# Two-block transformer kernel on one core: high-weight passes of a group of strips first, low-weight passes after them

## The chip, the cores and the metric

The kernel runs on one core of a Trainium2 chip. The metric is the device time of one execution in microseconds; less is better. A time is given as the median of several executions, and one further execution was taken with the hardware profiler on; all profile rows below are from that one.

## The reference

Two transformer blocks follow each other on 256 tokens of width 1024, all in fp32. The first has a differential attention and a neighbourhood attention, merged by gates; the second has a latent attention (`mla`) and a gated linear attention (`gla`). Each ends with a gated feed-forward network of width 2816. Nearly all of the arithmetic is products of the 256 x K activations with weight matrices:

```python
proj = rmsnorm(x, pre_mix_w) @ w_in                       # first block, 1024 -> 5120
merged = g_a * (y_a @ w_branch_a) + g_b * (y_b @ w_branch_b)
x = x + rmsnorm(merged @ w_out, post_mix_w)
f = (silu(h @ w_gate) * (h @ w_up)) @ w_down              # h = rmsnorm(x, pre_ffn_w)
x = x + rmsnorm(f, post_ffn_w)
z = rmsnorm(x, ln_mix) @ w_in_2                           # second block
h = x + (sigmoid(gate_a) * y_a + sigmoid(gate_b) * y_b) @ w_out_2
out = rmsnorm(h + ffn(rmsnorm(h, ln_ffn)), final_norm)
```

## The kernel before

**Split products.** Every fp32 operand of a product is split into a high and a low part. A product of a 128-token tile `t` (there are two) with a strip `kt` of 128 weight rows is three passes: high activations by high weights, low activations by high weights, high activations by low weights. A pass is one matmul for each of the two column pieces of the strip (512 columns each in most stages). The results add up in PSUM (`acc`, two banks for each token tile). The order within a strip is high-high, low-high, high-low; where the activations of a stage have just been normalised (`out`, `up0`, `gla_og`, `out2`, `up20`), strip 0 has its low-high pass last, because that one waits for the low half of the activations (`late_low`).

**Strips and the ring.** The 249 weight units (a unit is a strip of 1024 columns or two narrow ones) go through a ring of nine slots. SyncE issues the DMA of unit u when unit u-9 has been used for the last time (`slot_free`, line 522). ScalarE then makes the high part (`weights_high`, line 587), VectorE subtracts it from the raw weights to make the low part (`weights_low`, lines 1171 and 1174). Only the first token tile waits for them (`high_ready`, `low_ready`); the last pass of a strip for the second token tile signals `weights_used`.

**Order.** `timeline()` writes one list of steps, and every engine walks it in order. In most stages strips go in groups: in `run(name, [4, 4])` four strips for tile 0, the same four for tile 1, then the next four. `gla_og` is one group of 8, `down` has groups 4, 4, 4, 5, 5, `v_a_q_b` groups of 2, `gla_qkv`, the branches and `mla_o` of 4. The attention stages (`k_b_v_b`, `gate_a`, `gate_b`, `latent`, `gate_a2`, `uq`, `ukv`, `gate_b2`, `gla_o`) have groups of one strip. Other steps stand between strips: `norm_turn` turns the activations of the next product on TensorE (line 880), and `{(0, 2): ...}` puts it right behind strip 2 of tile 0. `take` is the work of ScalarE, VectorE and GpSimd on a finished tile, and signals that `acc` is free.

**When weights are split.** ScalarE and VectorE split a unit at the place in the list that its due time gives: 3 product times ahead of its first use, not sooner than 2.8 after the slot was released (`free`), at the latest 2 ahead. One product time (three passes of 1024 columns) is the unit of that clock.

Of the kernel before, what the change touches and what calls it, by code (L numbers as in the profile page):

```python
# [32 lines left out]
TOKS = SEQ // P  # L33
# [20 lines left out]
RING = 9  # L54
# [93 lines left out]
def timeline(last=None):  # L148
# [3 lines left out]
    out = []  # L152

    def do(*step):
        return ("do",) + step

    def mm(name, group, tasks=(), lead=0, every=1):


        n = SC[name][2]  # L160
        items = [("mm", name, t, kt, None) for g in range(0, n, group) for t in range(TOKS)
                 for kt in range(g, min(g + group, n))]
        left = list(tasks)
        for i, it in enumerate(items):
            out.append(it)
            if it[3] == n - 1:
                out.append(("take", name, it[2]))
            if left and i >= lead and (i - lead) % every == 0:
                out.extend(left.pop(0))
        for rest in left:  # L170
            out.extend(rest)

    def run(name, sizes, after={}, halves=False):

        first, n = 0, SC[name][2]
        for size in sizes:
            for t in range(TOKS):
                kts = range(first, first + size)
                if halves and t == TOKS - 1 and first + size == n:
                    for b in range(2):  # L180
                        out.extend(("mm", name, t, kt, b) for kt in kts)
                        out.append(("take_half", name, t, b))
                    continue
                for kt in kts:
                    out.append(("mm", name, t, kt, None))
                    out.extend(after.get((t, kt), ()))
# [95 lines left out]
def program(nc, known, last, ins, out):  # L282
# [6 lines left out]
    with ctx:  # L289
# [153 lines left out]
        for st in steps:  # L443
            when.append(clock)
            if st[0] == "mm":
                u = unit_of(st[1], st[3])
                need.setdefault(u, clock)
                clock += width_of(st[1]) / 1024 * (1.0 if st[4] is None else 0.5)
                free[u] = clock
        due = [0.0] * n_units  # L450
# [405 lines left out]
        def _(pe):  # L856
# [35 lines left out]

            def product(name, t, kt, half_):
                u = unit_of(name, kt)
# [23 lines left out]
                sl = slice(t * P, (t + 1) * P)  # L918
                if late_low and name != "qk_a":

                    passes = ((xh, hi), (xh, lo), (xl, hi))
                else:
                    passes = ((xh, hi), (xl, hi), (xh, lo))
                for n, (lhs, w) in enumerate(passes):
                    if t == 0 and w is lo:

                        pe.wait_ge(*at("low_ready", (u, kt)))
                    if late_low and lhs is xl:
                        pe.wait_ge(*at(*late_low))
                    for b, (_, _, width, d) in enumerate(pieces):  # L930
                        if half_ in (None, b):
                            i = nc.tensor.matmul(acc[:, 2 * t + b, 0:width], lhs[:, k0, sl],  # L932
                                                 w[:, u % RING, base + d:base + d + width],
                                                 start=(kt == 0 and n == 0), stop=(kt == kts - 1 and n == 2))
                if half_ == 0:
                    if kt == kts - 1:
                        i.then_inc(*tick("mm_done", (name, t, 0)))
                elif kt == kts - 1:
                    i.then_inc(*tick("mm_done", (name, t)))
                    if name in ("gate_a", "gate_b"):  # L940
                        acc_reader[t] = [("vec", ("gate_sum", name, t))]
                    elif name in ("out2", "down2"):
                        acc_reader[t] = [("residual", (name, t, 1))]
                    else:
                        acc_reader[t] = [(s, (name, t)) for s in ACC_READ.get(name, ("acc_vec",))]
                elif t == TOKS - 1 and last_strip(name, kt):
                    i.then_inc(*tick("weights_used", u))

# [842 lines left out]
```

## Time and profile before

| what | value |
|---|---|
| median of 3 runs | 832.0 us (825.95 to 832.68) |
| profiled execution, whole | 833.18 us |
| its span, first to last instruction | 831.1 us |
| TensorE (PE) busy | 788.9 us, 95% |
| matmuls, each with a weight load of its own | 4019 |
| VectorE (DVE), ScalarE (ACT), GpSimd (POOL) busy | 486.6, 399.0, 95.4 us |
| mean granted TensorE clock | 0.982 |

The time of the profiled execution is its span and 2.1 us around it. A wait stands in square brackets behind the instruction that it held up, with what ended it.

### The profile page before, as it was taken

How to read it: one execution, taken by the hardware profiler on the slowest of the kernel's cores; microseconds unless marked ns; L12 is line 12 of the kernel's file. 1: busy time of each engine (PE TensorE's matmuls, PEld its weight loads, DVE VectorE, ACT ScalarE, POOL GpSimd, SP SyncE). 2: the span in 40 equal slices, each digit the busy share in tenths (PEclk: the TensorE clock that was granted, in tenths of full speed). 3: DMA queues.
4: the chain of work that ended last, by engine and by line, in shares of the span. 5: the costliest groups of instructions: out<-in, count | busy, mean ns of one | idle time of the engine just before them, and what ended most of it. 6: DMA issues, size and time to landing. Idle time of an engine off the chain costs nothing.

```text
span 831.1 us, 10478 instructions
## 1 busy us (share of the span) xinstructions
PE 788.9 (95%) x4019; PEld 653.1 (79%) x4019; DVE 486.6 (59%) x677; ACT 399.0 (48%) x574; POOL 95.4 (11%) x149
## 2 busy tenths in 40 slices
PE   8989898899999999999999879899899999999996
PEld 6878776678878888988887767777788888889885
DVE  5576744367666566664454577744485655657533
ACT  6355654453545445544353624546454544454431
POOL 1880000000120000000011242130001100000000
PEclk9999899999999999999999969999999999999999
DMA  8864252235655565655464615523335655555531
GB/s 301 269 218 150 78 175 77 84 118 203 205 175 176 186 203 173 194 166 175 130 219 127 206 51 146 154 80 123 90 125 190 204 188 171 179 175 200 203 127 50
DMA packets 55072, 134.34 MB, mean 162 GB/s; under 512 B 6839, under 2 KB 12142, under 8 KB 55022
## 3 DMA queue, kind: packets, MB, share of 16 engines
q1 hardware_dynamic: 54512, 132.34, 49.3%
q10 hardware_dynamic: 510, 1.33, 0.5%
q8 instruction: 32, 0.52, 0.3%
q14 instruction: 18, 0.15, 0.1%
HBM read 132.60 MB, written 1.05 MB: 161 GB/s over the span
## 4 chain that ended last, share of the span: by engine, by line
PE 78%; ACT 8%; DVE 7%; issue 4%; DMA 1%; POOL 1%; SPq 0%; ACTq 0%; DVEq 0%; POOLq 0%
PE acc L932 70%; PE aux L880 4%; ACT weights_high L587 3%; DVE weights_low L1174 2%; PE aux L1027 2%; ACT probs L741 1%; DMA weights_raw<-in_w_in_dram 1%; DVE probs L1391 1%; PE aux L995 1%; ACT probs_T L754 1%; PE aux L1006 1%; PE aux L1099 1%; DVE gates L1244 0%; POOL stats L1591 0%; DVE level_decay L1473 0%
## 5 line engine op out<-in xcount | busy, mean ns | idle before, releaser
L1174 DVE SCALAR_TENSOR_TENSOR weights_low<-weights_raw,gain_columns,weights_high 128x1024 fp32r<-128x1024 f32 (+4 forms) x189 | 229.5, 1250 | 58.6 <-ACT weights_high L587 58.4
L932 PE MATMUL acc<-weights_high,h_high 128*128 128x512 f32 (+4 forms) x768 | 237.2, 390 | 10.5 <-DVE k_rope L1300 3.3
L932 PE MATMUL acc<-weights_low,h_high 128*128 128x512 f32 (+4 forms) x768 | 229.2, 380 | 1.4 <-DVE weights_low L1174 1.2
L932 PE MATMUL acc<-weights_high,h_low 128*128 128x512 f32 (+4 forms) x768 | 229.9, 381 | 0.0
L587 ACT ACTIVATE weights_high<-weights_raw,gain_columns 128x1024 fp32r<-128x1024 f32 (+4 forms) x189 | 194.8, 1073 | 12.1 <-DMA weights_raw<-in_w_in_dram 10.2
L932 PEld LDWEIGHTS acc<-weights_low,h_high 128*128 128x128 f32 x768 | 142.1, 191 | 30.3 <-DVE weights_low L1174 2.9
L932 PEld LDWEIGHTS acc<-weights_high,h_high 128*128 128x128 f32 x768 | 137.6, 192 | 35.2 <-DVE k_rope L1300 3.6
L932 PEld LDWEIGHTS acc<-weights_high,h_low 128*128 128x128 f32 x768 | 142.2, 191 | 27.9 <-DVE h_low L1193 0.4
L1171 DVE TENSOR_TENSOR weights_low<-weights_raw,weights_high 128x1024 fp32r<-128x1024 f32 x68 | 81.0, 1220 | 38.3 <-ACT weights_high L587 38.2
L587 ACT ACTIVATE weights_high<-weights_raw 128x1024 fp32r<-128x1024 f32 x68 | 69.2, 1055 | 45.0 <-DMA weights_raw<-in_ffn_w_down_dram 20.9
L1590 POOL TENSOR_SCALAR stats<-stats 128x1 f32<-128x1 f32 (+1 forms) x17 | 7.2, 426 | 640.9 <-ACT row L600 299.1
L932 PE MATMUL acc<-weights_high,y_high 128*128 128x512 f32 (+1 forms) x148 | 46.9, 398 | 2.1 <-ACT gates_a L631 1.1
L643 ACT ACTIVATE silu_tmp<-acc,stats 128x512 f32<-128x512 f32 (+1 forms) x24 | 15.6, 650 | 65.0 <-PE acc L932 65.0
L932 PE MATMUL acc<-weights_low,y_high 128*128 128x512 f32 (+1 forms) x148 | 45.2, 386 | 0.1
L932 PE MATMUL acc<-weights_high,y_low 128*128 128x512 f32 (+1 forms) x148 | 45.1, 386 | 0.0
L741 ACT ACTIVATE probs<-probs,stats 128x256 f32<-128x256 f32 (+1 forms) x48 | 23.2, 483 | 45.0 <-DVE stats L1391 44.9
L1284 DVE SCALAR_TENSOR_TENSOR silu_tmp<-silu_tmp,acc 128x512 f32<-128x512 f32 (+1 forms) x24 | 15.4, 643 | 49.9 <-ACT silu_tmp L643 49.9
L1193 DVE SCALAR_TENSOR_TENSOR y_low<-aux,y_high 128x512 fp32r<-128x512 f32 (+1 forms) x20 | 12.8, 650 | 45.5 <-ACT y_high L595 45.5
L932 PE MATMUL acc<-weights_high,f_high 128*128 128x512 f32 x112 | 36.1, 396 | 0.0
L932 PE MATMUL acc<-weights_low,f_high 128*128 128x512 f32 x112 | 36.0, 395 | 0.0
L932 PE MATMUL acc<-weights_high,f_low 128*128 128x512 f32 x112 | 36.0, 395 | 0.0
L595 ACT ACTIVATE y_high<-aux 128x512 fp32r<-128x512 f32 (+1 forms) x20 | 11.1, 565 | 48.5 <-PE aux L880 48.5
(232 smaller groups left out, 733.9 us busy)
## 6 DMA issues: line engine op xcount, KB each, us to landing
weights_raw<-in_w_in_dram SPq DMA_DIRECT2D x64, 512.0 KB, 4.4
weights_raw<-in_w_down_dram SPq DMA_DIRECT2D x22, 512.0 KB, 4.6
weights_raw<-in_ffn_w_down_dram SPq DMA_DIRECT2D x22, 512.0 KB, 4.3
weights_raw<-in_w_gate_dram SPq DMA_DIRECT2D x40, 256.0 KB, 3.4
weights_raw<-in_w_up_dram SPq DMA_DIRECT2D x40, 256.0 KB, 4.1
weights_raw<-in_ffn_w_gate_dram SPq DMA_DIRECT2D x40, 256.0 KB, 3.4
weights_raw<-in_ffn_w_up_dram SPq DMA_DIRECT2D x40, 256.0 KB, 4.0
weights_raw<-in_w_out_dram SPq DMA_DIRECT2D x16, 512.0 KB, 3.6
```

The source lines that it names most:

```text
L587: nc.scalar.activation(hi[:, u % RING, d:d + w], raw[:, u % RING, d:d + w], ACT.Copy, scale=1.0 if g is None else gcol[:, g:g + 1])\
L595: nc.scalar.activation(dst[0][:, kt0:kt0 + n, t * P:(t + 1) * P], aux[bank][:, 0:n * P].rearrange("p (k s) -> p k s", k=n), ACT.Copy, scal ...
L643: nc.scalar.activation(fe[:, t, 0:w], a0[:, 0:w], ACT.Tanh, scale=stat(("half", (tag, t))))\
L741: j = nc.scalar.activation(T[:, i % 2, hb * 256:hb * 256 + n], T[:, i % 2, hb * 256:hb * 256 + n], ACT.Exp, scale=-1.0, bias=stat(("min", ...
L754: nc.scalar.activation(probs_T[kind][:, i % 2, 0:w * 256].rearrange("p (h n) -> p h n", h=w)[:, :, 0:n], aux[2][:, 0:w * 256].rearrange("p ...
L880: i = nc.tensor.transpose(aux[bank][0:w, n * P:(n + 1) * P], src, ident[:, :])
L932: i = nc.tensor.matmul(acc[:, 2 * t + b, 0:width], lhs[:, k0, sl], w[:, u % RING, base + d:base + d + width], start=(kt == 0 and n == 0), ...
L1027: m = nc.tensor.matmul(aux[3][:, c], probs_T[kind][:, i % 2, hb * 256 + kt * P:hb * 256 + (kt + 1) * P], v[:, kt, c], start=(kt == 0), sto ...
L1171: i = nc.vector.tensor_tensor(lo[:, u % RING, c], raw[:, u % RING, c], hi[:, u % RING, c].bitcast(F32), ALU.subtract)
L1174: i = nc.vector.scalar_tensor_tensor(lo[:, u % RING, c], raw[:, u % RING, c], gcol[:, g:g + 1], hi[:, u % RING, c].bitcast(F32), ALU.mult, ...
L1193: nc.vector.scalar_tensor_tensor(dst[1][:, kt0:kt0 + n, s], aux[bank][:, 0:n * P].rearrange("p (k s) -> p k s", k=n), scale, dst[0][:, kt0 ...
L1284: then(nc.vector.scalar_tensor_tensor(e, e, 1.0, a0[:, 0:w], ALU.add, ALU.mult))
```

## The change

In each group of strips of a token tile, all passes with the high weights run first (high-high and low-high of strip 0, of strip 1, and so on), and then the passes with the low weights of all strips of the group. `mm` items carry the strips whose low passes follow (`lows`: the whole group behind its last strip, none behind the others). Work that stands between strips in the list keeps its place in the list. The low-high pass of strip 0 is now always second. `weights_used` of a strip is signalled by its low pass, and the planner's `free` follows that. Where a group is one strip, the order is as before.

```diff
+    def lows(kt, group):
+        return tuple(group) if kt == group[-1] else ()
...
                 for kt in kts:
-                    out.append(("mm", name, t, kt, None))
+                    out.append(("mm", name, t, kt, None, lows(kt, kts)))
                     out.extend(after.get((t, kt), ()))
...
-                free[u] = clock
+                for k in st[5]:
+                    free[unit_of(st[1], k)] = clock
...
-                if late_low and name != "qk_a":
-                    passes = ((xh, hi), (xh, lo), (xl, hi))
-                else:
-                    passes = ((xh, hi), (xl, hi), (xh, lo))
-                for n, (lhs, w) in enumerate(passes):
-                    if t == 0 and w is lo:
-                        pe.wait_ge(*at("low_ready", (u, kt)))
-                    if late_low and lhs is xl:
-                        pe.wait_ge(*at(*late_low))
...
+                run_pass(xh, k0, hi, u, base, kt == 0, False)
+                if late_low:
+                    pe.wait_ge(*at(*late_low))
+                run_pass(xl, k0, hi, u, base, False, False)
+                for k in lows:
+                    v = unit_of(name, k)
+                    if t == 0:
+                        pe.wait_ge(*at("low_ready", (v, k)))
+                    (yh, _), k1 = operand(name, k)
+                    i = run_pass(yh, k1, lo, v, (k % PER.get(name, 1)) * width_of(name), False, k == kts - 1)
...
+                    elif t == TOKS - 1 and last_strip(name, k):
+                        i.then_inc(*tick("weights_used", v))
```

## Rows read from the trace of the kernel before

**Rows 1.** The page's costliest groups: busy, mean ns, idle time before, its releaser.

```profile
L932 PE MATMUL acc<-weights_low,h_high 128*128 128x512 f32 (+4 forms) x768 | 229.2, 380 | 1.4 <-DVE weights_low L1174 1.2
```

**Rows 2.** Timeline of PE, `up1`: start, duration (us), engine and line, what, count.

```profile
249.31 0.71 PE L932 MATMUL acc<-weights_high,h_high 128*128 128x512 f32 x2
249.86 0.62 PE L932 MATMUL acc<-weights_high,h_low 128*128 128x512 f32 x2
250.32 0.63 PE L932 MATMUL acc<-weights_low,h_high 128*128 128x512 f32 x2
```

**Rows 3.** Timelines of ACT and PE, `qk_a`, strips 3 and 4, then tile 1.

```profile
12.14 2.44 ACT L587 ACTIVATE weights_high<-weights_raw,gain_columns 128x1024 fp32r<-128x1024 f32 x2 [1.47 <-DMA weights_raw<-in_w_in_dram]
...
15.24 0.61 PE L932 MATMUL acc<-weights_high,h_high 128*128 128x512 f32 x2
```

**Rows 4.** Timeline of PE, `v_a_q_b`, strip 7 of tile 0.

```profile
54.41 1.22 PE L932 MATMUL acc<-weights_high,h_high 128*128 128x512 f32 x2 [2.47 <-ACT weights_high L587]
```

**Rows 5.** Timeline of PE, `branch_a`, strip 3 of tile 0, then tile 1.

```profile
182.75 0.73 PE L932 MATMUL acc<-weights_high,y_high 128*128 128x512 f32 x2 [0.21 <-ACT weights_high L587]
...
184.64 0.62 PE L932 MATMUL acc<-weights_high,y_high 128*128 128x512 f32 x2
```

**Rows 6.** Timelines of DVE and PE, `out`: merged rows of tile 1, strip 3.

```profile
204.47 1.29 DVE L1262 TENSOR_TENSOR row<-row,gates 128x512 f32<-128x512 f32 x2
...
206.78 0.72 PE L932 MATMUL acc<-weights_high,h_high 128*128 128x512 f32 x2
```

**Rows 7.** Timelines of DVE and PE, end of `out` and start of `up0`.

```profile
221.86 1.41 DVE L1274 SCALAR_TENSOR_TENSOR x<-row,stats,x 128x512 f32<-128x512 f32 x2
...
229.28 1.41 DVE L1274 SCALAR_TENSOR_TENSOR x<-row,stats,x 128x512 f32<-128x512 f32 x2 [0.92 <-POOL stats L1591]
...
223.24 1.03 PE L880 MATMUL aux<-ident,x 128*128 128x128 f32 x8
...
232.63 0.62 PE L932 MATMUL acc<-weights_high,h_high 128*128 128x512 f32 x2
```

**Rows 8.** Timelines of SP, ACT and PE, `gla_og` tile 1 and `gla_qkv` tile 0.

```profile
424.82 2.37 SPq L522 DMA_DIRECT2D weights_raw<-in_w_in_dram  x3
...
429.05 1.15 ACT L587 ACTIVATE weights_high<-weights_raw,gain_columns 128x1024 fp32r<-128x1024 f32 x1 [4.39 <-DMA weights_raw<-in_w_in_dram]
431.30 1.15 ACT L587 ACTIVATE weights_high<-weights_raw,gain_columns 128x1024 fp32r<-128x1024 f32 x1 [1.10 <-DMA weights_raw<-in_w_in_dram]
432.97 1.15 ACT L587 ACTIVATE weights_high<-weights_raw,gain_columns 128x1024 fp32r<-128x1024 f32 x1 [0.51 <-DMA weights_raw<-in_w_in_dram]
...
434.18 0.68 ACT L656 ACTIVATE silu_og<-acc,stats 128x512 f32<-128x512 f32 x1
...
423.62 0.48 PE L932 MATMUL acc<-weights_high,h_high 128*128 128x512 f32 x2
...
431.78 0.70 PE L932 MATMUL acc<-weights_high,h_high 128*128 128x512 f32 x2
...
436.90 0.73 PE L932 MATMUL acc<-weights_low,h_high 128*128 128x512 f32 x2 [1.24 <-DVE weights_low L1174]
```

**Rows 9.** Timeline of ACT, `down`, a strip behind a strip that also waited.

```profile
376.74 1.06 ACT L587 ACTIVATE weights_high<-weights_raw 128x1024 fp32r<-128x1024 f32 x1 [0.19 <-DMA weights_raw<-in_w_down_dram]
```

**Rows 10.** Timeline of PE, `latent`, strip 0 of tile 1.

```profile
458.64 0.54 PE L932 MATMUL acc<-weights_high,h_high 128*128 128x384 f32 x2 [0.87 <-DVE gla_v L1236]
```

**Rows 11.** Timelines of DVE and PE, `out2`: merged rows of tile 1, strip 3.

```profile
616.00 1.29 DVE L1262 TENSOR_TENSOR row<-row,gates_a 128x512 f32<-128x512 f32 x2
...
618.27 0.71 PE L932 MATMUL acc<-weights_high,h_high 128*128 128x512 f32 x2
```

**Rows 12.** Timeline of ACT, `up1`, strips 3 and 4.

```profile
250.65 2.19 ACT L587 ACTIVATE weights_high<-weights_raw,gain_columns 128x1024 fp32r<-128x1024 f32 x2
```

**Rows 13.** Windows: us, busy (count) PE, PEld, DVE, ACT, POOL, PEclk, DMA share, GB/s.

```profile
54.20:57.60 3.40, 3.19 (x8) 2.52 (x9) 2.71 (x3) 1.43 (x3) 3.00 (x7) 0.50 0.58 236
...
151.90:158.40 6.50, 3.74 (x24) 3.32 (x24) 2.87 (x7) 1.72 (x6) 0.00 (x0) 1.00 0.25 81
```

More of the change, by code:

```diff
@@ L155, in do @@
         return ("do",) + step
+    def lows(kt, group):
+        return tuple(group) if kt == group[-1] else ()
     def mm(name, group, tasks=(), lead=0, every=1):
         n = SC[name][2]
-        items = [("mm", name, t, kt, None) for g in range(0, n, group) for t in range(TOKS)
-                 for kt in range(g, min(g + group, n))]
+        items = [("mm", name, t, kt, None, lows(kt, range(g, min(g + group, n)))) for g in range(0, n, group)
+                 for t in range(TOKS) for kt in range(g, min(g + group, n))]
         left = list(tasks)
@@ L180, in run @@
                     for b in range(2):
-                        out.extend(("mm", name, t, kt, b) for kt in kts)
+                        out.extend(("mm", name, t, kt, b, lows(kt, kts)) for kt in kts)
                         out.append(("take_half", name, t, b))
@@ L891, in _, with product @@
             NORMED = ("mix", "merged", "ffn", "mix2", "merged2", "ffn2")
-            def product(name, t, kt, half_):
+            def product(name, t, kt, half_, lows):
                 u = unit_of(name, kt)
@@ L918, in product, with run_pass @@
                 sl = slice(t * P, (t + 1) * P)
-                if late_low and name != "qk_a":
-                    passes = ((xh, hi), (xh, lo), (xl, hi))
-                else:
-                    passes = ((xh, hi), (xl, hi), (xh, lo))
-                for n, (lhs, w) in enumerate(passes):
-                    if t == 0 and w is lo:
-                        pe.wait_ge(*at("low_ready", (u, kt)))
-                    if late_low and lhs is xl:
-                        pe.wait_ge(*at(*late_low))
+                def run_pass(lhs, k, w, unit, at_column, first, last):
@@ L930, in product @@
                     for b, (_, _, width, d) in enumerate(pieces):
                         if half_ in (None, b):
[L932 to L947, printed above, removed]
+                            m = nc.tensor.matmul(acc[:, 2 * t + b, 0:width], lhs[:, k, sl],
+                                                 w[:, unit % RING, at_column + d:at_column + d + width],
+                                                 start=first, stop=last)
@@ new lines, in run_pass @@
+                    return m
+                run_pass(xh, k0, hi, u, base, kt == 0, False)
[8 more added lines that the diff above has]
+                    i = run_pass(yh, k1, lo, v, (k % PER.get(name, 1)) * width_of(name), False, k == kts - 1)
+                    if half_ == 0:
+                        if k == kts - 1:
+                            i.then_inc(*tick("mm_done", (name, t, 0)))
+                    elif k == kts - 1:
+                        i.then_inc(*tick("mm_done", (name, t)))
+                        if name in ("gate_a", "gate_b"):
+                            acc_reader[t] = [("vec", ("gate_sum", name, t))]
+                        elif name in ("out2", "down2"):
+                            acc_reader[t] = [("residual", (name, t, 1))]
+                        else:
+                            acc_reader[t] = [(s, (name, t)) for s in ACC_READ.get(name, ("acc_vec",))]
+                    elif t == TOKS - 1 and last_strip(name, k):
+                        i.then_inc(*tick("weights_used", v))
```

## The prediction

> **What bounds the kernel now.** I read the busy times first, then the groups of matmuls with the idle time ahead of them, then the timelines of the stages whose order changes. TensorE is busy 788.9 of 831.1 us (the table), in 4019 matmuls that the change neither adds to nor takes from. Its passes follow each other at 0.46 us (249.86 to 250.32), 0.55 for the first one after other work [rows 2]; a strip of one tile is three of them, 1.4 us. What the change can take away at most is the idle time ahead of the low passes: 1.4 us in all over 768 matmuls, 1.2 of it one wait for VectorE [rows 1, 8]. So the gain is bounded by little, and the question is what else an order of passes moves. Two things: the time at which a strip's high part, or a turn of activations between two strips, is wanted; and the time at which its slot in the ring comes free.
>
> **What it moves, in passes.** Take a group of four on tile 0. Strip 3 was wanted after 9 passes, and is now wanted after 6. Three passes of 0.46 us, 1.4 us, must be slack there, or the wait appears; and behind the wait there now stand 6 passes where there were 3. So where strip 3, or the turn right ahead of it, was already only just in time, the end of the group slips by up to three passes. The low parts are wanted later, or at the same pass for the last strip, so VectorE's splitting has more room everywhere. A slot was released after passes 15, 18, 21 and 24 of the group's 24, and now after 21 to 24. The next strip in that slot is used some 29 passes later (13 us), where a transfer takes 4.2 us [rows 8] and the split 1.15: in plain groups of four the ring hides this. In the attention stages the groups have one strip, and nothing moves but by what came before them.
>
> **The change part by part**, against the profiled execution (833.18 us: the span and 2.1).
>
> *Start, `qk_a`.* ScalarE gets strip 3 by DMA at 12.14 and has its high part 1.15 later, at 13.3 [rows 3, 8]. Before, three passes followed it and tile 1 began at 15.24. Now six do: 13.35 + 0.55 + 5 x 0.46 = 16.2. That is +0.95 us. The waits for low parts of strips 0 and 1, some 0.2 us, fall away ahead of that wait and so bring nothing.
>
> *`v_a_q_b`, strip 7.* TensorE waits 2.47 us for its high part, until 54.41 [rows 4]; ScalarE is held by its table work for the rotary angles, which hangs on an earlier turn, so it isn't late or early by the change. One pass more (low weights of strip 6) now stands behind the wait: +0.46, or 0.9 if it runs in the stretch at half clock that follows [rows 13]. I take 0.46, since that stretch ends at the same place.
>
> *`branch_a`, strip 3.* Its high part comes at 182.7, and held TensorE up by 0.21 us [rows 5]. Wanted 1.4 us earlier, it holds it up by 1.75, with six passes behind: 182.75 + 2.85 = 185.6 where tile 1 began at 184.64, +0.95.
>
> *`out`, turn of the merged rows.* It stands behind strip 2. The rows of tile 1 are ready at 204.47 + 1.29 = 205.76, the last four transposes end at 206.2, strip 3 began at 206.78 [rows 6]; it could now begin at 205.4 and is held until 206.2. Six passes end at 209.05, three ended at 208.25: +0.8. `out2` has the same: ready 617.29, strip 3 at 617.75 for 618.27, end 620.6 for 619.74 [rows 11], +0.85.
>
> *`out` into `up0`.* The turn of tile 0 stood at 223.24; it now comes to TensorE at 221.86, just when VectorE begins the two halves of x that it needs, which end at 222.6 and 223.3 [rows 7]. It ends at 223.7, six passes follow, and `out` ends at 226.55 for 225.5, +1.05. The turn of tile 1 then waits for x of tile 1, which ended at 230.7 [rows 7], 5.2 us behind the end of `out`. If all of that chain slips along, tile 1 of `up0` begins 2.4 late instead of at 232.63; if the 0.92 that VectorE stood behind GpSimd and what the square sum stood behind on ScalarE fall away, 1.1. I take 1.2, since both stood behind the turn of tile 0, which slips by less than `out` does.
>
> *`gla_og` and `gla_qkv`.* Here the group is 8 of 9 slots, the ring's worst case. Tile 1 of `gla_og` runs 24 passes from 423.62 to 431.78, 0.34 each. Before, slot 0 was free after three of them and SyncE issued the next load at 424.82; strips 1 to 3 of `gla_qkv` landed at 429.05, 431.30 and 432.97 [rows 8]. Now the first release comes after 17 passes, at 429.4, and eight come 0.34 apart. With the same 4.2 us and the same gaps, the strips land at 433.8, 436.05 and 437.7. TensorE wants strip 1 at 432.7. ScalarE adds 1.2 to each, and the planner now places strip 3's split behind the gate of `gla_og` (0.7 [rows 8]), which stands behind strip 2's: 436.05 + 1.2 + 0.7 + 1.2 = 439.15, and six passes end at 442.0, for 438.84 before (436.90 and four passes [rows 8]). That is +3.2. The lower bound is the closest that two landings come in these rows: in `down` ScalarE works 1.06 and waits 0.19 for the next, 1.25 apart [rows 9]. Then strip 2 is there before ScalarE has done with strip 1, strip 3's part is ready at 433.8 + 3 x 1.2 + 0.7 = 438.1, and the six passes end at 441.0: +2.1. I take 2.3, as eight issues in a row keep the queue full. The wait of 1.24 for the low part [rows 8] is already inside: it goes, and a longer one comes ahead of it.
>
> That is the place to weigh a rule. The rows give 4.2 us to the first landing and 2.25 and 1.67 to the next [rows 8]. The Trainium skill, DMA: Bandwidth & Descriptors, section Anatomy of one DMA — SWDGE (gpsimd) path, fits 2.0 us and the bytes at 436 GB/s for a transfer issued by GpSimd; ours are issued by SyncE. By that, 512 KB is 3.2 us (an estimate from that page) and 1.2 between transfers in a queue, and the sum would be about 1 us less. The measured gaps differ from it, and the sum goes by them.
>
> *Behind it, `latent`.* The turn that starts the decay chain comes three passes earlier in its group, so VectorE should reach the values of tile 1 earlier, and the wait of 0.87 [rows 10] mostly goes: -0.8, bounded by 0 and -0.9.
>
> *The feed-forward stages* (eight full ones a price could repeat in). In `up1` the group starts at 249.31; strip 3 was used at 253.5 and is now wanted six passes on, at 249.31 + 2.85 = 252.15. ScalarE has it at 250.65 + 1.15 = 251.8 [rows 2, 12]. 0.3 us is left, and ScalarE starts from the end of the same stage as TensorE does: no cost, but no cover for more. `down` loses its slack of one strip (the last, released four strips later) without using it up, by the same counting.
>
> **Sum:** 0.95 + 0.46 + 0.95 + 0.8 + 1.2 + 2.3 - 0.8 + 0.85 = 6.7. The bounds give 6 to 10. The new wait of some 2 us and two shorter ones in `gla_qkv` are like the one of 2.47 that was followed by 3.4 us at a granted clock of 0.50, which is 1.2 GHz [rows 4, 13]; but a stretch that begins with 3 us of hardly any TensorE work, at 151.9, kept 1.00 throughout [rows 13]. Half speed costs up to 1.7 us there; I add half of that, 0.85. So +7.6, 840.8 for the profiled execution. That one lay 1.2 above the median, so against the median: **839.5 us**. A measurement of this kernel can tell about 1% (8 us) from no change; the forecast lies just under it.
>
> **The rivals.** *Swallowed*: the first three terms (2.4 us) lie ahead of or in the attention part, whose chains have waits of their own. If some of these hang on transfers or GpSimd rather than on TensorE's last turn, the delay is taken up there. Against it: the waits seen there hang on ScalarE or VectorE work that TensorE released. Without these terms and the clock's: 836. *Not slower, by the clock*: the mean granted clock is 0.982, so 0.018 x 831 = 15 us of clock are lost, in stretches like the one of 3.4 us [rows 13] that cost up to 1.7 each. Shifted waits could let some of them go: from four fewer (6.8 us) on, the time is 832 or below; five give 831. For it: runs of one kernel differ by 6.7 us. Against: nothing in the new order shortens the long waits of the attention parts. *The feed-forward margin breaks*: if ScalarE's split of strip 3 comes later than the 0.3 us allow, each of eight stages pays; 0.7 us late costs 0.4 x 8 = 3.2 and decides from there on, which gives 843. *More half speed*: each larger new wait (1.75 in `branch_a`, 1.0 at `up0`, 2 in `gla_qkv`) is followed by a stretch like that of [rows 13], at 1.7 each: 838.7 + 5.1 = 844. By the rows, one wait was and one was not. The Trainium skill, Perfetto Trace Analysis, section Matmul Optimizations, says that matmuls should run back-to-back in batches, since the engine scales its power by use; by that rule alone this rival would be the forecast. That the change doesn't do what it says is no case of its own: where it does nothing, in groups of one strip, nothing is in the sum.
>
> **How the numbers follow.** Forecast (836.5 to 843): 0.52. Swallowed (833.5 to 836.5): 0.15. Not slower (under 833.5): 0.12. Feed-forward margin: 0.09. More half speed: 0.12. The range takes in the bounds of the sum and leaves out most of the third case and the top of the last two: 833 to 845. Slower by over 1% is above 840.3: 0.4 of the forecast and nearly all of the last two, 0.41. Faster by over 1% would need eight stretches at half speed to vanish or more than all waits for low parts: 0.03. Within 1%: 0.56.
>
> **What would show it.** Right: TensorE waiting for `weights_high` at strip 3 of `qk_a` and `branch_a` (near 1.8 us) and at strips 1 to 3 of `gla_qkv`; for the turned rows at `out`, `up0` and `out2`, with six passes behind each; no wait for `weights_low` there; the first load of `gla_qkv` issued 5 us later against `gla_og`. Wrong: TensorE's busy time lower by more than the clock's share, which would mean that passes cost something else in the new order; waits at strip 3 of every `up` stage; or a decay chain that starts earlier and shortens the waits of the gated attention by more than 0.9.

## The result

| | before | after |
|---|---|---|
| median | 829.23 us, 20 runs (825.57 to 836.59) | 834.54 us, 20 runs (828.2 to 839.05) |
| profiled execution | 833.18 us, span 831.1 | 830.46 us, span 828.4 |
| its mean granted TensorE clock | 0.982 | 0.993 |
| TensorE busy in it | 788.9 us | 783.4 us |

The ratio is 1.0056, with a 95% interval of 1.003 to 1.0083: the change makes the kernel slower by half a per cent, some 4.6 us. The forecast of 839.5 had the sign right and lay 7.5 us above the median known then. By the prediction's own bound of 1% this is still no change, though the interval leaves out 1.

**Two profiled executions that point the other way.** The span of after is shorter by 2.7 us, though its median is longer. The windows show why. Two stretches at half clock of the kernel before are at full clock in the profile of after (columns as in [rows 13]):

```profile
95.20:102.00 6.80, 5.89 (x17) 4.95 (x18) 4.59 (x14) 3.17 (x8) 1.23 (x2) 0.50 0.01 3
129.30:132.70 3.40, 3.02 (x10) 2.57 (x11) 1.27 (x2) 1.87 (x3) 0.00 (x0) 0.50 0.00 0
```

and after:

```profile
95.20:102.00 6.80, 4.89 (x28) 4.26 (x29) 5.31 (x15) 4.68 (x12) 1.23 (x2) 1.00 0.21 64
129.30:132.70 3.40, 3.40 (x20) 2.92 (x18) 3.02 (x3) 0.94 (x1) 0.00 (x0) 1.00 0.15 16
```

From the last strip of `k_b_v_b`, which starts 0.98 later than before (91.66 for 90.68), to `branch_a`, which starts 3.16 sooner (175.01 for 178.17), the chain gains 4.1 us. Whether that is the change's doing is a question for the experiments; so the two spans can't be subtracted, and stages are compared one by one, each by the difference of two starts in its own timeline.

**Stage by stage.** `qk_a`, strip 3 of tile 0, on PE (this view: start, duration in us, engine and line, what, count, wait). Its high part comes at 13.3, as reckoned; four low passes (x8) now stand behind the two high ones, and tile 1 begins 2.88 behind the strip (16.17 less 13.29), where it was 1.49 (15.24 less 13.75) in [rows 3]'s kernel. Then `v_a_q_b`, strip 7, with a wait like that of [rows 4]; and `branch_a`, where the 0.21 of [rows 5] has become 1.55:

```profile
13.29 0.73 PE L929 MATMUL acc<-weights_high,h_high 128*128 128x512 f32 x2 [0.54 <-ACT weights_high L592]
13.86 0.63 PE L929 MATMUL acc<-weights_high,h_low 128*128 128x512 f32 x2
14.33 2.00 PE L929 MATMUL acc<-weights_low,h_high 128*128 128x512 f32 x8
16.17 0.61 PE L929 MATMUL acc<-weights_high,h_high 128*128 128x512 f32 x2
...
54.83 1.08 PE L929 MATMUL acc<-weights_high,h_high 128*128 128x512 f32 x2 [2.31 <-ACT weights_high L592]
...
179.59 0.73 PE L929 MATMUL acc<-weights_high,y_high 128*128 128x512 f32 x2 [1.55 <-ACT weights_high L592]
180.16 0.62 PE L929 MATMUL acc<-weights_high,y_low 128*128 128x512 f32 x2
180.62 1.99 PE L929 MATMUL acc<-weights_low,y_high 128*128 128x512 f32 x8
182.45 0.61 PE L929 MATMUL acc<-weights_high,y_high 128*128 128x512 f32 x2
```

`out`: the merged rows of tile 1 on DVE, then their turn and strip 3 on PE (against [rows 6]). The turn of 202.42 waits for nothing: the rows (201.15, two of them in 1.29) are just done.

```profile
198.52 1.22 DVE L1180 TENSOR_TENSOR weights_low<-weights_raw,weights_high 128x1024 fp32r<-128x1024 f32 x1
199.89 1.22 DVE L1267 SCALAR_TENSOR_TENSOR gates<-gates,acc 128x1024 f32<-128x1024 f32 x1 [0.15 <-PE acc L929]
201.15 1.29 DVE L1271 TENSOR_TENSOR row<-row,gates 128x512 f32<-128x512 f32 x2
...
202.42 1.03 PE L885 MATMUL aux<-ident,row 128*128 128x128 f32 x8
203.21 0.72 PE L929 MATMUL acc<-weights_high,h_high 128*128 128x512 f32 x2
```

`out` into `up0` (against [rows 7]): both turns of x now wait 0.63 us, and tile 1 of `up0` begins at 231.81.

```profile
227.09 1.42 DVE L1283 SCALAR_TENSOR_TENSOR x<-row,stats,x 128x512 f32<-128x512 f32 x2
...
220.45 1.32 PE L885 MATMUL aux<-ident,x 128*128 128x128 f32 x8 [0.63 <-DVE x L1283]
...
227.89 1.32 PE L885 MATMUL aux<-ident,x 128*128 128x128 f32 x8 [0.63 <-DVE x L1283]
...
231.81 0.62 PE L929 MATMUL acc<-weights_high,h_high 128*128 128x512 f32 x2
```

`gla_og` into `gla_qkv` (against [rows 8]): SyncE issues the first of the eight loads at 428.83, 5.96 behind the start of tile 1 of `gla_og` (422.87) where it was 1.20. ScalarE idles 8.55 us for it, does two strips, then the gate of `gla_og` (L661), then strip 3; TensorE waits 1.47 and 0.94. In `latent` the wait of [rows 10] is gone.

```profile
428.83 4.20 SPq L527 DMA_DIRECT2D weights_raw<-in_w_in_dram  x8
...
432.46 2.41 ACT L592 ACTIVATE weights_high<-weights_raw,gain_columns 128x1024 fp32r<-128x1024 f32 x2 [8.55 <-DMA weights_raw<-in_w_in_dram]
...
434.93 0.68 ACT L661 ACTIVATE silu_og<-acc,stats 128x512 f32<-128x512 f32 x1
435.86 3.67 ACT L592 ACTIVATE weights_high<-weights_raw,gain_columns 128x1024 fp32r<-128x1024 f32 x3 [0.25 <-DMA weights_raw<-in_w_in_dram]
...
433.66 0.74 PE L929 MATMUL acc<-weights_high,h_high 128*128 128x512 f32 x2 [1.47 <-ACT weights_high L592]
...
437.06 0.73 PE L929 MATMUL acc<-weights_high,h_high 128*128 128x512 f32 x2 [0.94 <-ACT weights_high L592]
...
439.93 0.61 PE L929 MATMUL acc<-weights_high,h_high 128*128 128x512 f32 x2
...
458.87 0.54 PE L929 MATMUL acc<-weights_high,h_high 128*128 128x384 f32 x2
```

`out2`, on DVE and PE (against [rows 11]), looks like `out`: no wait for the turned rows.

```profile
612.23 1.29 DVE L1271 TENSOR_TENSOR row<-row,gates_a 128x512 f32<-128x512 f32 x2
...
613.50 1.03 PE L885 MATMUL aux<-ident,row 128*128 128x128 f32 x8
614.29 0.71 PE L929 MATMUL acc<-weights_high,h_high 128*128 128x512 f32 x2
```

And the groups of the page: the low passes lost their 1.4 us of idle time [rows 1], and the high-high passes took more of it, 12.4 for 10.5 in the group of the same name before.

```profile
L929 PE MATMUL acc<-weights_high,h_high 128*128 128x512 f32 (+4 forms) x768 | 235.8, 388 | 12.4 <-ACT weights_high L592 6.0
...
L929 PE MATMUL acc<-weights_low,h_high 128*128 128x512 f32 (+4 forms) x768 | 193.1, 378 | 0.1
```

The 36 us that the low group seems to have saved against [rows 1] are none: one matmul takes 378 ns for 380. A group's busy time counts overlapping instructions once, and eight low matmuls in a row now overlap each other instead of their neighbours of another group. TensorE's whole busy time is 5.5 us lower; 0.011 more of mean clock over 831 us is 9.1, so the clock covers it; in a second profile of each kernel, at clocks of 0.988 and 0.989, it is 784.5 before and 785.7 after.

### The profile page after: what moved, and what is told of

It reads as the page before. It is cut to its first block, busy times and chain, and to the rows that moved or that the text cites. A ratio compares the mean times of both kernels' runs of the same rounds, so it can differ in the third digit from the quotient of the medians.

```text
span 828.4 us, 10478 instructions
## 1 busy us (share of the span) xinstructions
PE 783.4 (95%) x4019; PEld 648.1 (78%) x4019; DVE 489.2 (59%) x677; ACT 400.0 (48%) x574; POOL 92.8 (11%) x149
## 3 DMA queue, kind: packets, MB, share of 16 engines
HBM read 132.60 MB, written 1.05 MB: 161 GB/s over the span
## 4 chain that ended last, share of the span: by engine, by line
PE 78%; ACT 7%; DVE 7%; issue 4%; DMA 2%; POOL 1%; SPq 0%; ACTq 0%; DVEq 0%; POOLq 0%
PE acc L929 70%; PE aux L885 4%; ACT weights_high L592 3%; DVE weights_low L1183 2%; DMA weights_raw<-in_w_in_dram 2%; ACT probs L746 1%; PE aux L1036 1%; DVE probs L1400 1%; PE aux L1004 1%; ACT probs_T L759 1%; PE aux L1015 1%; PE aux L1108 1%; DVE gates L1253 0%; DVE q_a_T L1371 0%; DVE row L1276 0%
## 5 line engine op out<-in xcount | busy, mean ns | idle before, releaser
L1183 DVE SCALAR_TENSOR_TENSOR weights_low<-weights_raw,gain_columns,weights_high 128x1024 fp32r<-128x1024 f32 (+4 forms) x189 | 232.0, 1264 | 60.3 <-ACT weights_high L592 60.1
L929 PE MATMUL acc<-weights_high,h_high 128*128 128x512 f32 (+4 forms) x768 | 235.8, 388 | 12.4 <-ACT weights_high L592 6.0
L929 PE MATMUL acc<-weights_low,h_high 128*128 128x512 f32 (+4 forms) x768 | 193.1, 378 | 0.1
L929 PEld LDWEIGHTS acc<-weights_low,h_high 128*128 128x128 f32 x768 | 139.3, 190 | 27.4 <-DVE weights_low L1183 0.5
L929 PE MATMUL acc<-weights_low,y_high 128*128 128x512 f32 (+1 forms) x148 | 38.2, 386 | 0.0
L929 PEld LDWEIGHTS acc<-weights_high,y_high 128*128 128x128 f32 x148 | 26.3, 188 | 9.3 <-ACT weights_high L592 2.0
L929 PEld LDWEIGHTS acc<-weights_low,y_high 128*128 128x128 f32 x148 | 27.7, 188 | 5.5
```

The costliest lines, as they stand in the source:

```text
L929: m = nc.tensor.matmul(acc[:, 2 * t + b, 0:width], lhs[:, k, sl], w[:, unit % RING, at_column + d:at_column + d + width], start=first, sto ...
L1183: i = nc.vector.scalar_tensor_tensor(lo[:, u % RING, c], raw[:, u % RING, c], gcol[:, g:g + 1], hi[:, u % RING, c].bitcast(F32), ALU.mult, ...
```

## Experiments

**How they are compared.** Each result lists the time and the mean granted clock of every execution. The clocks of one kernel run from 0.972 to 0.993, and its time follows: through 174 executions of seven kernels I laid lines with one common slope and a constant for each kernel. A lost microsecond of clock (one minus the clock, times 831) costs 0.735 us (two standard errors 0.04), and what is left scatters by 0.94. Leaving out the longest execution (840.04 us at a clock of 0.972) moves no difference by more than 0.02. The difference of the constants is called "at one clock" below; its error is two standard errors. The stages are read from the one profile of each run. Two profiles of one kernel agree to 0.02 us in most stages, but not in the front (table below) and in `gla_qkv`'s first group, where they differ by 0.4 to 0.9; a single execution's time, without the stages, says little.

**One token tile alone.** In both, the strips of the other tile have their three passes each. Here and in the next three edits low-high is second also in strip 0 of a stage whose activations were just normalised.

```diff
-    def lows(kt, group):
-        return tuple(group) if kt == group[-1] else ()
+    def lows(kt, group, name, t):
+        if t == 0:        # second kernel: t == 1
+            return tuple(group) if kt == group[-1] else ()
+        return (kt,)
```

> The new order on token tile 0 alone; tile 1 keeps all three passes of a strip together. Slip: by how much a tile's group ends later than in the kernel before, less what it was late already. Theory (a slip comes where strip 3, or the turn ahead of it, is only just in time on tile 0, and where tile 1's new order moves a turn or a slot's release): qk_a and branch_a slip by 0.95 us each as in the changed kernel; the end of out doesn't slip; gla_qkv ends 0 to 0.4 us earlier, since slots are released as before; latent gains 0.85. The turn of the merged rows in branch_b and mla_o goes back to its old time, so out and out2 slip by 0.8 each, as I had predicted for the full change. In all +2.4 us, 0.3%. Rival (the order itself costs, on either tile, through ScalarE, DMA or the passes): half of each of the changed kernel's slips, gla_qkv +0.95 among them, in all +2.3 us.

> The new order on token tile 1 alone. Theory: qk_a and branch_a don't slip; the turn of x in out, tile 1, holds TensorE up and out ends 1.05 us later; gla_og releases its slots 5 us later, but on tile 0 of gla_qkv only three passes stand behind strip 3, so it slips by 0.5 instead of 1.9; latent gains nothing. In all +1.6 us, 0.2%. Rival (as above): half of every slip, qk_a and branch_a +0.45 each.

Measured: 833.02 and 830.7, ratios 1.0027 (0.9999 to 1.0056) and 1.0005 (0.998 to 1.0031); at one clock +3.0 (0.6) and +2.0 (0.6). I had expected 2.4 and 1.6 in all. With tile 0 alone in the new order, `out`'s first group slips by 0.84 and `out2`'s by 0.87, as expected, which neither does in the whole change; `up0`'s slips by 1.36, which I hadn't expected. With tile 1 alone, `gla_qkv`'s first group takes 8.46 us, nearly the whole change's 8.90 and, in a second profile, 8.51, though its own strips on tile 0 stand in the old order; I had expected a slip of 0.5. With tile 0 alone it takes 5.83, where before took 7.06 and, in a second profile, 6.68: a gain of 1.0, where I had expected 0.4 at most. So the loss there comes from `gla_og`'s tile 1, which releases its slots late, and not from the early demand. (The places of the splits in the list move with the release; no run parts the two.) With tile 1 alone TensorE still waits for strip 1, on PE:

```profile
430.67 0.73 PE L931 MATMUL acc<-weights_high,h_high 128*128 128x512 f32 x2 [0.86 <-ACT weights_high L594]
```

**The merge by strip, and the late strips by strip.** Each line below stands for one kernel; strips that it leaves out have their three passes together, as `(kt,)`.

```diff
+        if name not in ("branch_b", "mla_o") or t == 0:    # merge_by_strip
+        if name not in ("qk_a", "branch_a"):               # late_strips
             return tuple(group) if kt == group[-1] else ()
```

> The changed kernel, but tile 1 of branch_b and of mla_o by strip, as before. Theory (VectorE was free for the merged rows in out because the turn in branch_b came three passes earlier and took VectorE's work behind it out of the way): the rows of tile 1 come 1.3 us later after the end of branch_b, and the first group of out slips by 0.8, of out2 by 0.85, against none in the changed kernel. Rival (out didn't slip for another reason, the planner or luck of the clock): no slip in out and out2.

> The changed kernel, but qk_a and branch_a by strip, as before. Theory: the slips of 0.95 us in qk_a and in branch_a vanish, waits for the high part of strip 3 at both go back to under 0.3, and every later slip stays as it was (out 1.05, up0 0.3, gla_qkv 1.9, latent -0.85). Rival (swallowed in the attention part): without the slip of qk_a the attention part ends no earlier against branch_a's start than in the changed kernel.

Measured: 834.84 and 832.1. In the first, `out`'s first group takes 7.19 us for 6.37 with the change, `out2`'s 7.19 for 6.33: +0.82 and +0.86, with the wait that I had predicted for the whole change. DVE and PE in `out`:

```profile
199.01 1.29 DVE L1204 SCALAR_TENSOR_TENSOR h_low<-aux,h_high 128x512 fp32r<-128x512 f32 x2 [1.47 <-ACT h_high L602]
200.22 1.22 DVE L1182 TENSOR_TENSOR weights_low<-weights_raw,weights_high 128x1024 fp32r<-128x1024 f32 x1
201.35 1.21 DVE L1269 SCALAR_TENSOR_TENSOR gates<-gates,acc 128x1024 f32<-128x1024 f32 x1
202.60 1.29 DVE L1273 TENSOR_TENSOR row<-row,gates 128x512 f32<-128x512 f32 x2
...
203.35 1.26 PE L887 MATMUL aux<-ident,row 128*128 128x128 f32 x8 [0.44 <-DVE row L1273]
204.36 0.71 PE L931 MATMUL acc<-weights_high,h_high 128*128 128x512 f32 x2
```

VectorE turns to the gates 1.34 us behind the end of `branch_b` (200.01), having done h_low and a split first; with the change it does so 0.20 behind it (199.89 for 199.69). In the second kernel `branch_a` takes 6.49 as before (7.43 with the change), and `out` to `up0`, `gla_qkv` and `latent` stay as with the change. For `qk_a` that profile proves little: its first strips ran at a granted clock of 0.50 (9.2 to 12.6 us), and there strip 3 isn't waited for in either order. From strip 3 to tile 1 it is 1.46 for 2.88, which is the number of passes alone; the whole first group took 8.05. At full clock that group takes 7.25 to 7.28 in five profiles of the old order, and 7.97 to 8.30 in four of the new one, each with a wait of 0.54 to 0.57 at strip 3; with such a stretch on the first strips, 8.05 and 8.06 in two others of the old order and 8.08 and 8.60 in two of the new one. So `qk_a` slips by 0.7 to 1.05, or, with such a stretch, by 0 to 0.55. Whether the slip comes out at the end of the attention part, the rival of that run, no profile can tell: from strip 7 of `v_a_q_b` to `branch_a` they differ by 7 us (118.6 to 126.0) with their stretches.

**The same two kernels again, and `gla_og` by strip, and `gla_qkv` alone.** The last keeps each strip's old order everywhere else, low-high last where it was last (the second part of the edit, which all edits below have too):

```diff
+        if name != "gla_og":       # og_by_strip
+        if name == "gla_qkv":      # qkv_alone, qkv_alone_2
             return tuple(group) if kt == group[-1] else ()
...
+                late = late_low if lows == (kt,) and name != "qk_a" else None
+                if not late:
+                    ...
+                    run_pass(xl, k0, hi, u, base, False, False)
                 for k in lows:
                     ...
+                    if late:
+                        pe.wait_ge(*at(*late))
+                        i = run_pass(xl, k0, hi, u, base, False, False)
```

> The kernel before, unchanged, for its stretches at half clock. Theory (they come and go from one execution to the next, whatever the order of passes): some of the stretches that the profiled execution of before had near 95 to 102, 129 and 484 to 498 us are missing here or lie elsewhere, and its span moves by about 0.8 to 1.7 us for each; the stages without such a stretch take the same time as before to 0.1 us. Rival (the order of the kernel before brings them about, and the new order takes them away): the same six stretches stand at the same places as in the first profile, within 1 us.

> The changed kernel, unchanged, for its stretches at half clock. Theory (they come and go whatever the order of passes): some of those that its first profile lacked, near 95 to 102 and 129 us, appear here, and each stage without such a stretch slips against the kernel before by what it slipped in the first profile: branch_a +0.94, the end of out +1.06, up0 +0.31, gla_qkv +1.90, latent -0.86, each to 0.1. Rival (the new order takes them away): none near 95 to 102 and 129 us, span near 828.4 again.

> The changed kernel with gla_og alone in the order by strip, so that its slots come free one after the other again; gla_qkv keeps the new order. Theory (the slip of 1.9 us in gla_qkv is the late release of gla_og's slots): first load of gla_qkv issued about 1.2 us behind the first pass of tile 1 of gla_og, as before; gla_qkv's first group on tile 0 takes about 5.8 us where it took 7.06 before and 8.90 after the change, so 1.2 less than before and 3.1 less than with the change; the whole 3 us below the changed kernel, near 831.5. Rival (the slip is the earlier demand for strips 1 to 3): the waits for the high parts of strips 1 and 3, 2.4 us in all, stay, and the group takes 8.4 to 8.9.

> The kernel before with the new order in gla_qkv alone; everywhere else each strip has its three passes as before. Theory (the order gains only where a wait for a low part stands, and loses by late release or by early demand of a strip that is just in time): the wait of 1.24 us for a low part goes, latent's wait of 0.87 goes, nothing else moves: -2.1 us, ratio to before 0.9975, between 0.996 and 0.999. Rival (the earlier demand in gla_qkv costs what the low wait gave, +0.4 beside late release): within 0.3 us of before but for latent, ratio 0.999 to 1.001.

Measured: 828.93 (before again), 833.29 (after again), 833.59 (831.5 expected), and 829.69 with a ratio of 0.999 (0.9962 to 1.0017) for the expected 0.9975. `gla_qkv`'s first group misses the 0.1 us that I had allowed: 0.38 and 0.39 shorter than in the first profiles, on both sides alike. **The clock:** the kernel before lacks its stretch at 54 us this time (and has one at 9.0), and the changed kernel has one at 129.5, and others at 95.4 and 153.4 (windows of the one, then of the other):

```profile
54.20:57.60 3.40, 2.75 (x11) 1.68 (x10) 2.15 (x4) 2.49 (x4) 2.93 (x8) 1.00 1.01 378
128.50:131.90 3.40, 3.05 (x10) 2.60 (x11) 1.30 (x2) 1.84 (x3) 0.00 (x0) 0.50 0.00 0
```

```profile
129.50:132.90 3.40, 3.40 (x9) 2.63 (x8) 3.00 (x3) 0.93 (x1) 0.00 (x0) 0.50 0.00 0
...
433.00:440.00 7.00, 4.91 (x23) 3.19 (x21) 2.33 (x3) 4.13 (x6) 0.00 (x0) 1.00 1.00 352
```

Over all executions the mean clock is 0.9862 before (81) and 0.9864 after (21); two standard errors of that difference are 0.002, worth 1.3 us. The stretches come and go from one execution to the next, and within that error the order of passes moves them neither way; where `gla_qkv` waits (433 to 440) the clock stayed at 1.00.

**`v_a_q_b` at full clock** on PE, first before again, then after again:

```profile
55.71 0.73 PE L932 MATMUL acc<-weights_high,h_high 128*128 128x512 f32 x2 [0.45 <-ACT weights_high L587]
56.28 0.63 PE L932 MATMUL acc<-weights_high,h_low 128*128 128x512 f32 x2
57.11 0.73 PE L932 MATMUL acc<-weights_low,h_high 128*128 128x512 f32 x2 [0.20 <-DVE weights_low L1174]
57.67 0.63 PE L932 MATMUL acc<-weights_high,h_high 128*128 128x512 f32 x2
```

```profile
55.24 0.73 PE L929 MATMUL acc<-weights_high,h_high 128*128 128x512 f32 x2 [2.29 <-ACT weights_high L592]
55.82 0.62 PE L929 MATMUL acc<-weights_high,h_low 128*128 128x512 f32 x2
56.28 1.10 PE L929 MATMUL acc<-weights_low,h_high 128*128 128x512 f32 x4
57.21 0.62 PE L929 MATMUL acc<-weights_high,h_high 128*128 128x512 f32 x2
```

Both need 1.97 us from strip 7 to tile 1: the additional pass fits where the low part was waited for. The first profile of before doesn't have that wait: its passes there ran at half speed, and the split was done in time.

**`gla_og` by strip** takes the high waits away: first load 1.19 behind tile 1's start, 6.49 us for `gla_qkv`'s first group, not the 5.8 expected, since strip 3's split still stands behind the gate and its low part is late by 0.46. **`gla_qkv` alone** has 5.95, with 0.15 of that wait left, and `latent` 1.10 for 1.95; at one clock these twelve executions are 1.3 (0.6) faster than before (1.4 against the executions of before in the same run alone), less than the 2.1 expected.

```profile
427.09 7.47 SPq L529 DMA_DIRECT2D weights_raw<-in_w_in_dram  x8
...
439.98 0.73 PE L931 MATMUL acc<-weights_low,h_high 128*128 128x512 f32 x2 [0.46 <-DVE weights_low L1185]
```

(SyncE and PE of `gla_og` by strip.) The same kernel was run a second time, with one that puts five stages back:

```diff
+        if name not in ("qk_a", "v_a_q_b", "branch_a", "out", "gla_og"):
             return tuple(group) if kt == group[-1] else ()
```

> The changed kernel with five stages back in the order by strip: qk_a, v_a_q_b, branch_a, out and gla_og; the new order stays in all others (branch_b, gla_qkv, mla_o, out2, and all up and down stages). Theory (the whole loss stands in those five, and the new order costs nothing in the other grouped stages): branch_a 0, end of out 0, up0 0, gla_qkv's first group at about 6 to 6.5 us where it was 7.06 before, latent -0.86; so 4 to 5 us under the changed kernel and 1 to 2 under the kernel before, at the same mean clock (where time at one clock is compared over all executions); ratio to before 0.998, between 0.995 and 1.000. Rival (part of the loss is spread over the feed-forward stages, too little in each to be seen as a wait): 1 to 3 us above the kernel before at the same clock, ratio over 1.001.

> The kernel before with the new order in gla_qkv alone, once more, to see whether it beats the kernel before. At the same mean clock it was 1.4 us faster (0.8 to 2.0) in twelve executions. Theory: again 0.8 to 2.0 at the same clock, gla_qkv's first group at 5.95 us where it was 7.06, latent -0.86; ratio 0.998. Rival (the 1.4 was the spread of the front, where nothing was changed): under 0.8 at the same clock.

Measured: 832.16, ratio 1.0025 (1.0005 to 1.0046), at one clock +1.0 (0.6); and 829.12, ratio 0.9984 (0.9962 to 1.0006). At one clock this second twelve alone is -0.7 (0.6), just under the 0.8 that I had set for it, with 6.65 us for `gla_qkv`'s first group and a wait of 0.46 for the low part; with the first twelve together it is -1.0 (0.4). The theory of the five fell. The loss of `out` and `up0` was still there, all of it in `up0`, whose turn of x (tile 1) waits 1.68 where it waited 0.31 before (this kernel, then before):

```profile
226.39 1.32 PE L887 MATMUL aux<-ident,x 128*128 128x128 f32 x8 [1.68 <-DVE x L1290]
...
230.08 1.31 PE L880 MATMUL aux<-ident,x 128*128 128x128 f32 x8 [0.31 <-DVE x L1274]
```

**`up0` back as well, and `up0` alone.**

```diff
+        if name not in ("qk_a", "v_a_q_b", "branch_a", "out", "up0", "gla_og"):  # six
+        if name != "up0":                                                      # up0
             return tuple(group) if kt == group[-1] else ()
```

> As five_by_strip, with up0 in the order by strip as well; the new order stays in branch_b, gla_qkv, mla_o, out2 and the up and down stages from up1 on. In five_by_strip the turn of x of tile 1, in up0 between strips 2 and 3, waited 1.68 us where it waited 0.31 before: the 1.37 that out and up0 lost together in the changed kernel stood in up0 alone. Theory (with that the last of the loss is found): up0 0 against the kernel before, its turn waiting about 0.3 again; at the same mean clock 0.4 less than the kernel before or better (five_by_strip lay 0.9 above, minus 1.37), like the kernel with the new order in gla_qkv alone (1.0 less); ratio 0.997 to 1.001. Rival (a small loss in the feed-forward stages too): 0.3 or more above the kernel before at the same clock.

> The changed kernel with up0 alone in the order by strip. Theory (out and up0 share one delay, since the turn of x of tile 1 hangs on the turn of tile 0 and on out's end): the end of out still slips by 1.06 against the kernel before, and up0 adds nothing more or gives some back, so 1.0 to 1.4 in all at the end of up0's first group. Rival (each of the two stages has a loss of its own): out +1.06, up0 back to 0 or -0.3, and the rest of the 1.37 gone.

Measured: 830.2, ratio 1.0008 (0.9973 to 1.0043), at one clock -0.9 (0.6), and the turn waits 0.32: the last of the loss is found, and the stages left in the new order (`branch_b`, `mla_o`, `out2` and the feed-forward ones) cost nothing that shows. The timelines say the same: from tile 1 of `up0` to `gla_og` it is 182.1 us in both profiles of before and in both of after. The other, 838.46 at a clock of 0.978, goes against my theory for it: `out` slips by 1.06 as with the change, but `up0`'s first group takes 6.36 for 7.12, and 0.28 of the 1.36 is left. Its turn waits for nothing:

```profile
234.87 1.03 PE L887 MATMUL aux<-ident,x 128*128 128x128 f32 x8
```

So the slip of `out` is hardly paid; x of tile 1 doesn't follow it. From the start of `out`, VectorE begins that x at 27.40 before (229.28 less 201.88) and at 27.40 after (227.09 less 199.69). What is paid is the three passes that stand behind the turn in `up0`: three times 0.455 is 1.36.

**The stages add up.** Times in us, from the start of one pass to that of another; "front" runs from the first pass of `qk_a` to strip 7 of `v_a_q_b`, "out to up0" from the start of `out` to tile 1 of `up0`, the others are a first group on tile 0 (`latent`: strip 0). The last columns set the sum of the differences to before against the difference at one clock.

| kernel (profiles) | front | `branch_a` | out to up0 | `gla_qkv` | `latent` | `out2` | sum | at one clock |
|---|---|---|---|---|---|---|---|---|
| before (2) | 46.0* | 6.48 | 30.76 | 6.87 | 1.95 | 6.34 | 0 | 0 |
| after (2) | 46.7* | 7.43 | 32.12 | 8.71 | 1.10 | 6.33 | +4.0 | +3.9 (0.5) |
| tile 0 alone | 46.7* | 7.43 | 32.95 | 5.83 | 1.10 | 7.21 | +2.8 | +3.0 (0.6) |
| tile 1 alone | 46.0* | 6.48 | 31.04 | 8.46 | 1.96 | 6.33 | +1.9 | +2.0 (0.6) |
| five by strip | 46.0* | 6.47 | 32.09 | 7.10 | 1.10 | 6.33 | +0.7 | +1.0 (0.6) |
| six by strip | 46.0* | 6.47 | 30.74 | 6.46 | 1.10 | 6.33 | -1.3 | -0.9 (0.6) |
| `gla_qkv` alone (2) | 46.0* | 6.47 | 30.75 | 6.30 | 1.10 | 6.35 | -1.4 | -1.0 (0.4) |

(*) The front alone differs between profiles of the same order: 45.34 to 46.84 in seven with the old order on tile 0, 46.27 to 47.21 in six with the new one. The table has the two means, 46.0 and 46.7, so 0.5 either way stands behind each sum, and some 0.4 for `gla_qkv`: that the sums come as near to the last column as they do is in part chance.

## Why the prediction was right and wrong

**Right in direction, too large by about 3.6 us.** My sum was +7.6; the stages give +4.0 and the comparison at one clock +3.9. The median of 834.54 lies in the range 833 to 845, but under the forecast's own band (836.5 to 843): it fell where I had put "Swallowed", at 0.15, and mostly for another reason.

- **`qk_a` strip 3 and `branch_a` strip 3** (+0.95 each): `branch_a` measured 0.94 to 0.98 in every profile, with six passes behind the wait as worked out. `qk_a` measured 0.93 from one first profile to the other (16.17 for 15.24), and 0 to 1.05 over all profiles; its wait was 0.54 and not near 1.8, with another of 0.38 ahead of strip 1.
- **`v_a_q_b` strip 7** (+0.46): zero. The pass took the place of a low wait of 0.20 and the work around it, which that profile couldn't show. And of `qk_a`'s slip, what arrives at strip 7 is 0.7 on the mean of the profiles, uncertain by half a microsecond: whether the rival "Swallowed" was right in part here is not shown.
- **`out`, turn of the merged rows (+0.8), and `out2` (+0.85): the step that failed.** I held the time of the merged rows fixed and moved only TensorE's demand. But the change also moves a turn inside `branch_b` and `mla_o`, on tile 1, three passes ahead; VectorE's work on it (h_low and a split) is then done before `branch_b` ends, and the gates come 1.1 us sooner. The run with only these two stages put back has both slips, 0.82 and 0.86, just as I priced them: the price was right, the input had moved. In the whole change neither slips (6.37 and 6.33 for 6.38 and 6.34), so 1.65 of the sum was not there.
- **`out` into `up0`** (+1.2): +1.36, inside its bounds of 1.1 and 2.4. At 1.1 the waits ahead of x of tile 1 would take up 1.3 of the slip; they took up the 1.06 by which `out` slips (the 0.92 behind GpSimd is gone), x of tile 1 stayed, and three passes behind its turn are the price.
- **`gla_qkv`** (+2.3, bounds 2.1 to 3.2): +1.8 in both pairs of profiles, below the lower bound. The mechanism held; the transfers were mis-sized. The first load was issued 5.96 behind tile 1's start, as reckoned (5.8), but ScalarE had the first strip at most 3.63 later (432.46 less 428.83). I said 4.2 and put the landing at 433.8, which is 4.4 behind 429.4; with 433.6 the bounds would be 1.9 and 3.0. ScalarE began the next strip 1.25 behind the first (the line of two above, with 0.11 of idle time between them), where the rows gave 2.25, and strip 3 at 435.86, 3.4 behind the first, where they gave 3.9. Its split stood behind the gate, as I had said, but in this profile the transfer ended last, 0.25 behind the gate; in the second one strip 3 was already there. The Trainium skill, DMA: Bandwidth & Descriptors, section Anatomy of one DMA — SWDGE (gpsimd) path, gives 3.2 for that transfer and 1.2 for each behind it (an estimate from that page, which fits transfers issued by GpSimd). The trace is nearer to that than to the rows that I took on the first two landings (3.63 and 1.25), and further from it on the third (2.15 behind the second, where the rows gave 1.67).
- **`latent`** (-0.8): -0.85, in every profile with `gla_qkv` in the new order on tile 0.
- **The half-clock stretch** (+0.85): `gla_qkv`'s new waits kept 1.00, and the mean clock is the same to 0.0002. That is known to 1.3 us only, so a term of 0.85 elsewhere can't be ruled out; but "Not slower" (6.8 us and more) and "More half speed" (5.1) are refuted as effects of the change. The stretch at 151.9, which I named as one that kept 1.00, held at 0.50 from 153.4 to 156.8 in the second profile of the changed kernel: one execution was no ground for it.
- **The feed-forward margin** held: the six-stage run shows no loss there, and no matmul waits between tile 1 of `up0` and `gla_og`.

What is left of the miss is the base: I reckoned from 832.0, the median of three, and over 81 executions the mean is 830.7.

That `gla_qkv` and `latent` gain from the new order is shown by the kernel that has it there alone: 1.0 us (0.4) faster than before at one clock, though no single ratio leaves out 1. The kernel with six stages by strip is as good within its error (0.9, 0.6), and the gain is an eighth of a per cent.

## What to carry to other kernels

Reordering passes moves three things at once: when an operand is wanted, when its buffer comes free, and when the work queued behind a moved step is done; price all three, the last also in the stage before the one that you look at. Passes put behind a just-in-time arrival cost their own length, and a group that nearly fills the ring should release its slots one by one. When two profiles differ by stretches at another clock, compare stages, or all executions at one clock, and not spans.

## What the runs showed of the hardware

The mean granted clock of one and the same kernel lay between 0.972 and 0.993 over 81 executions (0.978 and up in 80 of them). In the profiles these are stretches of some 3.4 us at 0.50 that came and went at nearly the same places. From 0.978 to 0.993 is a spread of some 9 us by the slope above (0.015 x 831 x 0.735), more than twice what the change costs. A wait of 2.3 us at strip 7 of `v_a_q_b` was followed by such a stretch in one execution of the changed kernel and not in the other (2.29). Of eight 512 KB loads that SyncE issued within 4.2 us, ScalarE had the first 3.63 us behind its issue, the second 1.25 and the third 3.4 behind the first.
